# A ring of ten weight tiles instead of nine, with half the scratch for GpSimd's dynamic DMAs

**Profiler page.** The page is one execution under the profiler, slowest core; times in us unless marked ns, Lnnn a source line. Parts: engine busy times, 40 slices in busy tenths (PEclk is TensorE's granted clock), DMA queues, the critical chain, the costliest instruction groups (busy, mean ns, idle before and its releaser), DMA issues.

```text
span 570.5 us, 7176 instructions; the slowest of 8 cores (562.4 to 570.5 us)
## 1 busy us (share of the span) xinstructions
PE 343.3 (60%) x2644; PEld 199.8 (35%) x2644; DVE 172.8 (30%) x296; ACT 85.1 (15%) x182; POOL 200.0 (35%) x145
## 2 busy tenths in 40 slices
PE   1799998999999998856756000000000466666587
PEld 1767867566889875632112000000000000000022
DVE  0900611130322842101000774777777100000011
ACT  2623234223323312100010000000000100000001
POOL 0884656405224630000000063679766423230000
PEclk9899998999999999988665555555555655555569
DMA  8999999969979989996999999999999999999993
GB/s 221 345 342 342 338 340 325 326 212 314 342 265 324 342 324 334 334 349 214 331 342 348 343 346 330 326 337 348 342 339 341 327 341 339 346 331 346 330 336 119
DMA packets 27204, 182.85 MB, mean 321 GB/s; under 512 B 3297, under 2 KB 3713, under 8 KB 6177
## 3 DMA queue, kind: packets, MB, share of 16 engines
q1 hardware_dynamic: 17666, 114.97, 59.6%
q0 software_dynamic: 9216, 67.11, 34.8%
q10 hardware_dynamic: 288, 0.31, 0.2%
HBM read 182.12 MB, written 0.26 MB: 320 GB/s over the span
## 4 chain that ended last, share of the span: by engine, by line
DMA 51%; PE 32%; DVE 7%; issue 5%; POOL 2%; ACT 2%; SPq 1%; DVEq 0%; ACTq 0%; POOLq 0%
DMA later<-in_u,expert_index 15%; DMA later<-in_v,expert_index 15%; DMA ring<-in_w_k 13%; DMA ring<-in_w_query 7%; PE bank L866 5%; PE bank L976 5%; PE bank L919 3%; PE bank L900 3%; PE bank L915 3%; PE bank L916 3%; PE bank L998 3%; DVE later L828 2%; PE bank L896 2%; POOL w_lo L376 1%; PE bank L1141 1%
## 5 line engine op out<-in xcount | busy, mean ns | idle before, releaser
L1141 PE MATMUL bank<-later,work 128*32 128x512 f32 x160 | 37.2, 1029 | 156.3 <-DVE work L833 131.9
L376 POOL TENSOR_TENSOR w_lo<-ring,w_hi 128x512 fp32r<-128x512 f32 x64 | 86.1, 1367 | 84.1 <-ACT w_hi L410 82.9
L866 PE MATMUL bank<-ring,own_t 128*32 128x512 f32 x448 | 65.4, 710 | 15.7 <-DMA ring<-in_w_query 13.3
L1141 PEld LDWEIGHTS bank<-later,work 128*32 128x32 f32 x160 | 4.8, 139 | 188.0 <-issue 188.0
L915 PE MATMUL bank<-x_hi,w_hi 128*128 128x256 f32 x256 | 67.1, 294 | 4.7 <-ACT w_hi L410 4.7
L916 PE MATMUL bank<-x_lo,w_hi 128*128 128x256 f32 x256 | 65.3, 287 | 0.0
L354 POOL DMA_INDIRECT later<-in_u,expert_index x20 | 36.2, 1809 | 82.0 <-DVE expert_index L817 59.9
L915 PEld LDWEIGHTS bank<-x_hi,w_hi 128*128 128x128 f32 x256 | 50.2, 196 | 7.2 <-issue 7.1
L828 DVE SCALAR_TENSOR_TENSOR later<-later,work 128x2048 f32<-128x2048 f32 x20 | 45.9, 2297 | 19.6 <-DMA later<-in_u,expert_index 19.2
L916 PEld LDWEIGHTS bank<-x_lo,w_hi 128*128 128x128 f32 x256 | 50.2, 196 | 0.1
L359 POOL TENSOR_TENSOR small<-small,const 128x8 f32<-128x8 f32 (+3 forms) x9 | 9.9, 1105 | 113.0 <-DVE small L570 99.3
(11 more groups left out here) (203 smaller groups left out, 344.5 us busy)
## 6 DMA issues: line engine op xcount, KB each, us to landing
ring<-in_w_k SPq DMA_DIRECT2D x16, 1024.0 KB, 16.4
ring<-in_w_q SPq DMA_DIRECT2D x16, 1024.0 KB, 21.9
ring<-in_w_query SPq DMA_DIRECT2D x16, 1024.0 KB, 18.6
ring<-in_w_out SPq DMA_DIRECT2D x15, 1024.0 KB, 18.0
ring<-in_w_v SPq DMA_DIRECT2D x10, 1024.0 KB, 14.8
ring<-in_w_gate SPq DMA_DIRECT2D x9, 1024.0 KB, 25.5
ring<-in_w_idx SPq DMA_DIRECT2D x16, 552.0 KB, 9.8
later<-in_w_v SPq DMA_DIRECT2D x5, 1024.0 KB, 13.0
```

The lines of the kernel that those rows point to most:

```text
L376: nc.gpsimd.tensor_tensor(WL[:, u, :], w, WH[:, u, :].bitcast(F32), ALU.subtract).then_inc(lo_ready, 1)
L866: ins = mm(blocks(bank, b), lhsT, w[:, BW * b:BW * (b + 1)], start=first, stop=last)
L1141: ins = mm(blocks(PEERBANK, b), DG[:, g, :], PICKED[pick_slot(n)][:, BW * b:BW * (b + 1)], start=g == 0, stop=g == PICKS - 1)
```

**Old kernel.**

- times of the kernel, us: 572.15, 574.6, 596.77
- profiled execution, us: 572.14
- its span, slowest core (all cores), us: 570.5 (562.4 to 570.5)
- PE, DVE, ACT, POOL busy: 60%, 30%, 15%, 35%
- bytes moved by DMA, this core: 182.85 MB, mean 321 GB/s
- packets of GpSimd's software queue: 9216, 67.11 MB
- chain that ended last: DMA 51%, PE 32%, DVE 7%, issue 5%

**Computes.**

```python
hn = rms_norm(h, norm_mix)
qa, ka, va, qb, kb, vb, qi, ki, wi = split(hn @ w_in)
out_a = chunked_relpos_attention(rms(qa), rms(ka), va, rel_bias)     # 8 heads of 128
out_b = dsa_attention(rope(rms(qb)), rope(rms(kb)), vb, qi, ki, wi)  # indexer, top 64 keys
h = h + concat([out_a, out_b]) @ w_out
# PEER: per token and head (8), two top-16 lists of sub-keys, then the 16 best pairs
qv = rms_norm(h, norm_ffn) @ peer_query
expert = e1 * 128 + e2                       # 16384 experts
act = gelu(x . expert_u[expert]);  coef = softmax(score) * act
h = h + sum(coef * expert_v[expert])
h = h + sigmoid(rms_norm(h, norm_ple) @ ple_gate) * (p @ ple_proj)
```

**Change tried.** The program is built with a scratch area of 8192 bytes per partition for GpSimd's dynamic DMAs, where it was the default of 16 KB. `ring` has ten slots of 8 KB per partition instead of nine. Eleven gate tiles still load early: gate 9, which had an area in `yt`, now goes through the ring, and gate 10 has the first half of `yt`.

```diff
-RING = 9
+RING = 10
+EARLY = 11
+SCRATCH = 8192
...
-LATE = [("gate", k) for k in range(RING + 2, KC)] + [("proj", 0), ("proj", 1)]
-BESIDE = [("v", 9)] + [("v", t) for t in range(11, 16)] + [("out", 8), ("gate", RING), ("gate", RING + 1)] + LATE
+LATE = [("gate", k) for k in range(EARLY, KC)] + [("proj", 0), ("proj", 1)]
+BESIDE = [("v", 9)] + [("v", t) for t in range(11, 16)] + [("out", 8)] + [("gate", k) for k in range(RING, EARLY)] + LATE
...
-    areas = [cut(stage, 2 * D, D)] + [cut(later, j * D, D) for j in range(6)] + [cut(ytreg, j * D, D) for j in range(2)]
+    areas = [cut(stage, 2 * D, D)] + [cut(later, j * D, D) for j in range(6)] + [cut(ytreg, j * D, D) for j in range(EARLY - RING)]
...
-    nc = bass.Bass("TRN2", target_bir_lowering=False)
+    nc = bass.Bass("TRN2", target_bir_lowering=False, dynamic_dma_scratch_size=SCRATCH)
```

**Estimate beforehand.** The prediction took transfers to bind the kernel, 182.85 MB per core at 324 to 349 GB/s. Its terms, 0 - 3.1 us from a fast run of 572 to 575 us, gave about 570.5 us, range 566.5 to 575.5 us.

**After the run.** The edit hardly moved the run time (-0.32%).

The changed kernel takes 571.33 us (median of 20 runs, 569.46 to 572.7); the kernel before took 573.46 us in the same comparison. The ratio is 0.9968, with a 95% interval of 0.9956 to 0.998: faster by 0.2 to 0.44%, 1.1 to 2.5 us, with 1.8 us as the middle. The ratio compares fast executions alone (the kernel before had slow ones, up to 596.77 us), and so differs a little from the ratio of the medians. The profiled execution of the changed kernel has a span of 569.7 us on its slowest core, core 3 again.

The account below looks back on a forecast made before the run.

Parts of the forecast that it names:

- one tile of 1.05 MB at 340 GB/s, 3.1 us, fits into the gap at 252 to 264 us: Ahead of the query product: one more query tile fits whole into 4.8 us of idle DMA, gaining 3.1 us.
- filling the gap at 120 to 126 us shortens nothing: At DMA share 0.27, matmuls keep the chain up to 255.94 us, so a tile landing earlier gains 0 us.
- from the query product to the end transfers set the pace, so time gained there reaches the end: Query product, gathers and late gate tiles: transfers set the pace without a further gap, so 3.1 us should reach the end.
- half the scratch costs nothing: At the gathers: ten in flight, 90 packets for each engine, were taken to fit in either scratch size; cost 0.
- the way to lose 11.9 us: Within the 64 gathers: halved descriptor area fills once, GpSimd waits, DMA idles about 11.9 us; time would be 582.4 us.

**Why the prediction was right, and its size too large.**

I had predicted 570.5 us, 0.5% less; 571.33 us was measured, 0.32% less (0.2 to 0.44%). The direction and the mechanism held, and the time lies in the range; the gain was put at 3.1 us and measured 1.8 us, so it was over-sized by 1.3 us (0.6 to 2.0 us).

**The main cause.** With ten slots one query tile more is sent before the ring is full; it moves while TensorE works through the output product and the DMA engines would otherwise stand still, and that is the gain. It is shown from both sides. With the deeper ring taken from the query tiles alone and left everywhere else, the kernel took 574.46 us, ratio 1.0008 (0.9989 to 1.0027): nothing of the gain is left. With the deeper ring for query and gate tiles alone, and the nine-slot wait for every tile ahead of them, it took 570.92 us, ratio 0.9949 (0.9925 to 0.9973): all of it is there. With one slot less than before for the query tiles it took 578.41 us, ratio 1.0079. That the gate tiles gain nothing by themselves follows from the first of these, in which they kept the deeper ring.

**Step: one tile of 1.05 MB at 340 GB/s, 3.1 us, fits into the gap at 252 to 264 us. Mis-sized.** The gap of 4.8 us that I had read was that of one core in one execution. In the same execution the eight cores idled for between 0.2 and 4.8 us at 246 to 270 us, 2.4 us on average, and on most of them less than a tile; a gap gives back no more than its own width. In three profiles with nine slots for query tiles (the kernel before, the one with only the scratch halved, and the one with the deeper ring taken from the query tiles alone) the slowest core idled 4.8, 2.6 and 2.6 us. Capped at 3.1 us these average 2.8 us; the change's own profile still has 1.2 us idle on its slowest core. The difference, 1.6 us, lies within the measured 1.1 to 2.5 us. The rates of all eight cores give nearly the same without choosing a core: at 246 to 270 us they moved 310, 314 and 319 GB/s on average in these three profiles, 336 and 340 GB/s in the two with ten slots for query tiles. The mean of the latter is 24 GB/s higher; over 24 us that is 0.57 MB, a little over half a tile, or 1.7 us at 340 GB/s. That these are the right terms to weigh is argued, not shown: each is from one profile, and the slowest core changes from one execution to the next. A rival for part of the shortfall stays open. With the deeper ring for query and gate tiles alone the gain was 2.9 us (1.5 to 4.3 us), near the full 3.1, so the deeper ring ahead of them may cost something; the two intervals overlap, and on average over the cores the late gate tiles went out at 528.5 us in the change and at 528.7 us there.

**Step: filling the gap at 120 to 126 us shortens nothing. Held, and the trace shows where the gain goes.** On average over the cores the DMA share rose from 0.764 to 0.855 at 114 to 132 us, and from 0.849 to 0.944 at 156 to 174 us, a gap that the prediction did not name. That is about 3.3 us of idle time filled ((0.091 + 0.095) x 18 us). At 198 to 222 us it fell from 0.97 to 0.81, 3.9 us of new idle time. The queue is in order, and the next tiles in it, five value tiles, need a buffer that is free only when TensorE is through the last key projection (issue at 208.37 us before and 210.35 us after, on core 3). What arrived early ahead of that point only let the queue stand longer there. With the deeper ring taken from all tiles ahead of the query tiles the time did not rise (570.92 us).

**Step: from the query product to the end transfers set the pace, so time gained there reaches the end. Held.** The share is 0.99 at 270 to 540 us in the change and before alike, and on core 3 the last wait for query tiles ended 1.3 us earlier, the late gate tiles went out 1.5 us earlier (530.92 instead of 532.39 us) and the result 0.9 us earlier (566.78 instead of 567.63 us). On average over the eight cores, which leaves out the choice of a core, the late gate tiles went out at 529.8, 530.6 and 530.9 us in the three profiles with nine slots for query tiles, at 528.5 and 528.7 us in the two with ten, and at 535.2 us with eight for the query tiles alone: 1.8 us earlier with ten than with nine, as much as the kernel gained.

**Step: half the scratch costs nothing. Held in the time, though the reason given was incomplete.** With the scratch alone halved the kernel took 573.58 us, ratio 1.0005 (0.9987 to 1.0022). I had argued that ten gathers in flight fit. What I had named as the way to lose 11.9 us, that the area fills once within the 64 gathers, seems to happen, but GpSimd is late by about 1 us and not by 11.9 us, and none of it shows in the time; the last section has the rows.

**What to carry to other kernels.**

In this kernel a deeper ring of tiles paid only where the ring was full while the DMA engines idled, and where the consumer waited for transfers right after. One more slot gained 1.8 us of the 3.1 us that a tile takes, so size such a gain by the width of the gap and not by the tile. The reverse can cost more: one slot less than nine for the query tiles lost 4.5 us (3.3 to 5.8 us). An in-order queue that had to stand for a buffer wiped out the lead gained before it (3.3 us filled, 3.9 us newly idle), so look for the last such wait and count from there. On several cores read the width of the gap on each of them, not on the one that the page shows; and when a ring's depth is tested, look for tiles at its end that would wait for a much later stage: here the nine-slot wait for query and gate tiles gave 581.0 us (ratio 1.0131), and for query tiles alone 574.46 us (1.0008), so that one gate tile, which then waited for the gate product, cost about 7 us.

**What the runs showed of the hardware that had not been expected.**

The gathers show what looks like a halved descriptor area being used up. GpSimd's instructions in the changed kernel on core 3, from the 56th gather to the 59th (start us, us, what, idle before and what ended it):

```profile
486.10 0.93 POOL L356 DMA_INDIRECT later<-in_v,expert_index  x1 [2.24 <-PE bank L1143]
490.37 0.95 POOL L356 DMA_INDIRECT stage<-in_v,expert_index  x1 [3.34 <-issue]
491.90 0.93 POOL L356 DMA_INDIRECT stage<-in_v,expert_index  x1 [0.58 <-issue]
495.05 0.93 POOL L356 DMA_INDIRECT stage<-in_v,expert_index  x1 [2.22 <-PE bank L1143]
```

The same four gathers in the kernel before:

```profile
486.85 0.94 POOL L354 DMA_INDIRECT later<-in_v,expert_index  x1 [1.82 <-PE bank L1141]
490.26 0.94 POOL L354 DMA_INDIRECT stage<-in_v,expert_index  x1 [2.47 <-PE bank L1141]
493.14 0.94 POOL L354 DMA_INDIRECT stage<-in_v,expert_index  x1 [1.95 <-PE bank L1141]
496.27 0.94 POOL L354 DMA_INDIRECT stage<-in_v,expert_index  x1 [2.19 <-PE bank L1141]
```

And with the scratch alone halved, on core 1, the 57th gather and the one behind it:

```profile
493.97 0.95 POOL L356 DMA_INDIRECT stage<-in_v,expert_index  x1 [3.41 <-issue]
495.68 0.94 POOL L356 DMA_INDIRECT stage<-in_v,expert_index  x1 [0.76 <-issue]
```

In both kernels with 8 KB, and at the same gather, the 57th of 64, GpSimd starts about 1 us later than the rhythm of its neighbours, with an idle time of 3.34 and 3.41 us that no other engine ended; with the default scratch the same gather has 2.47 us and waits for TensorE. The next gather follows after 0.58 and 0.76 us, so the delay is made up at once. It is not chance: in the traces of all eight cores of the seven kernels with 8 KB, 56 in all, the 57th gather has such an idle time, 2.77 to 4.65 us long, and no gather behind it has one over 0.8 us that no engine ended; in all eight traces of the kernel before the 57th waits for TensorE (1.82 to 3.15 us). A gather takes 27.6 us from issue to landing at the median with the scratch alone halved, and the ratio of that kernel is 1.0005, so the delay doesn't show in the time.

The Trainium skill, "DMA: Bandwidth & Descriptors", section "The descriptor swizzle", has a transfer of 1 MiB to 128 partitions, issued by GpSimd, emit nine read and nine write descriptors for each engine, and its section "Terms" gives a descriptor 16 bytes. By these figures, with one of the two kinds counted in the area, an estimate is 56 x 9 x 16 = 8064 bytes per engine for the first 56 gathers and 8208 for 57, so that an area of 8192 bytes would be used up exactly at the 57th. The profile agrees as far as it can show it: 9216 packets over 64 gathers and 16 engines are nine each, and the irregular gather is the 57th in every trace with 8 KB. With both kinds in one area, the same working puts the end of 8192 bytes at the 29th gather and that of the default area at the 57th, where the kernel before shows nothing irregular. That the area is one ring for each engine, and that the pause is its wrap, was not tested.
